# The first norm's conditioning in four column blocks, with the first projection group computed between them

### Which function is being tuned?

```python
cond = jax.nn.silu(c)                                    # c: (1, 1024)
for layer in range(2):
    mod = cond @ w_ada[layer] + b_ada[layer]             # w_ada: (1024, 6*1024), f32
    sh1, sc1, gt1, sh2, sc2, gt2 = jnp.split(mod, 6, axis=-1)
    h = rmsnorm(x, norm_gains[layer, 0]) * (1.0 + sc1) + sh1
    proj = h @ w_in[layer]      # heads, latent, indexer, pooling, gates: one wide product
    # three causal token mixers on parts of proj, three sigmoid gates, output projection
    x = x + gt1 * rmsnorm(mixer_output, norm_gains[layer, 1])
    # then h with sh2, sc2 into a dense (layer 0) or expert (layer 1) SwiGLU, and gt2
```

### What does the change do?

The two first segments are loaded in four blocks of 256 columns, all eight row tiles of a block and segment in one load, and the slots of the first 13 loads are written out. Of a block's eight row tiles TensorE multiplies three with the conditioning vector, straight from the ring, and VectorE sums the other five; TensorE adds VectorE's sum into the same bank. Block by block the result is read, the two matching pairs of column tiles of x are modulated and split, and TensorE makes the products of the first projection group for them, both token tiles, before it goes to the next block. (in, 0, 0) and (in, 0, 1) are loaded between the blocks. Later conditioning loads move by a place or two in the list. The small loads go from ScalarE's queue to SyncE's, behind its sixth load. Left out of the diff below: the declaration of two semaphores, the table of banks, and the waits before a reused sum buffer.

```diff
     KH = KD // 2
+    BY_TENSOR = 3
     F_CHUNKS = [(512 * j, min(512, FE - 512 * j)) for j in range((FE + 511) // 512)]
...
         else:
-            s = [("ada", 0, n, q) for n in range(2) for q in range(QUARTERS)] + [("in", 0, 0)]
-            for j in range(NIN):
-                if j > 0:
-                    s.append(("in", 0, j))
-                    s += [("ada", 0, n, q) for n, q in ada_beside(j - 1)]
+            block = [[("ada", 0, n, b) for n in range(2)] for b in range(KD // 2)]
+            s = block[0] + [("in", 0, 0)] + block[1] + block[2][:1] + [("in", 0, 1)] + block[2][1:] + block[3]
+            for j in range(2, NIN):
+                s.append(("in", 0, j))
+                for i in [[0], [1, 2]][j - 2] if j < 4 else [j - 1]:
+                    s += [("ada", 0, n, q) for n, q in ada_beside(i)]
             s += [("ada", 0, n, q) for n, q in ada_beside(NIN - 1)]
...
     WEIGHT_SLOTS, ADA_SLOTS = (0, 1, 2, 3), (4, 5)
+    FIRST_SLOTS = [0, 1, 2, 3, 4, 5, 0, 1, 3, 4, 1, 5, 2]
     SLOT, TURN, PREVIOUS, LANDED, taken, turns = [], [], [], [], [[] for _ in range(NS)], [0] * (2 * NS)
     for n, key in enumerate(LOADS + [("expert", i) for i in range(UNIT)]):
-        if n < 2 * QUARTERS or key[0] == "expert" or key[:2] in (("in", 1), ("br", 1), ("out", 1)):
+        if n < len(FIRST_SLOTS):
+            among = FIRST_SLOTS[n:n + 1]
+        elif key[0] == "expert" or key[:2] in (("in", 1), ("br", 1), ("out", 1)):
             among = range(NS)
...
+            if l == 0 and n < 2:
+                return 2 * q + n + 1
             return QUARTERS * (SEGS * l + n) + q + 1
...
                 eng.wait_ge(acc_done, sums_to(l, j, key[3]))
+                if l == 0 and j < 2:
+                    eng.wait_ge(by_tensor, 2 * key[3] + j + 1)
             elif kind == "in":
...
                 kind, l, j = key[:3]
-                if kind == "ada":
+                if kind == "ada" and j < 2:
+                    d = columns(s, w_ada[0], D * j + 256 * key[3], 256)
+                elif kind == "ada":
                     d = sp.dma_start(place(s, D, 2), quarter_rows(l, j, key[3]))
...
                 d.then_inc(loaded[s], 16)
-                if key == ("in", 0, 1):
+                if n == NS - 1:
+                    sp.wait_ge(zeroed, 2)
+                    for dst, src in small:
+                        sp.dma_start(dst, src, allow_slow_non_contiguous=True).then_inc(small_loaded, 16)
+                if key == ("in", 0, 2):
                     gain_row(sp, 0, 2)
...
                 return slice(HEAD * (h % 2), HEAD * (h % 2) + HEAD)
+            def block_rows(b):
+                for n in range(2):
+                    key = ("ada", 0, n, b)
+                    wait_loaded(pe, key)
+                    if n == 0:
+                        wait_free(pe, "mod", b)
+                    w, o = w_tile(key, 256), bank("mod", b)
+                    for m in range(2):
+                        for k in range(BY_TENSOR):
+                            last = mm(o[:, 2 * n + m:2 * n + m + 1], w[:, k, m * P:(m + 1) * P], cond[:, k:k + 1], (n, m, k) == (0, 0, 0), False,
+                                      skip_group_check=True)
+                    last.then_inc(by_tensor, 1)
+            def block_columns(b):
+                pe.wait_ge(acc_done, sums_to(0, 1, b))
+                for n in range(2):
+                    for m in range(2):
+                        i = 2 * n + m
+                        at = 256 * b + m * P
+                        last = mm(bank("mod", b)[:, i:i + 1], acc[:, n, at:at + P], ones[:, 0:1], False, i == 3, skip_group_check=True)
+                last.then_inc(full_of("mod", b), 1)
+            def first_group(b):
+                j = b // 2
+                w = sum(n for _, n in NATURAL[1])
+                wt = pair_tile(("in", 0, j), w, KH)
+                wait_h(0, 0, 2 * b)
+                for k in (2 * b, 2 * b + 1):
+                    kk = k - KH * j
+                    if kk < KH - 1:
+                        pe.wait_ge(first_low, (KH - 1) * j + kk + 1)
+                    else:
+                        wait_split(pe, ("in", 0, j))
+                    for t in range(TT):
+                        if k == 0:
+                            wait_free(pe, "in", 0, 1, t)
+                        last = mm3(bank("in", 0, 1, t)[:, 0:w], tokens(k, slice(t * P, (t + 1) * P)), [x[:, kk, :] for x in wt], k == 0, k == KD - 1)
+                        if k == KD - 1:
+                            last.then_inc(full_of("in", 0, 1, t), 1)
+                if b == 1:
+                    last.then_inc(half_used, 1)
...
             for l in range(DEPTH):
+                if l == 0:
+                    block_rows(0)
                 transpose_x("xT", l)
                 if l == 0:
-                    ada_seg(0, 0)
-                    ada_seg(0, 1)
-                for j in range(NIN):
+                    block_columns(0)
+                    for b in range(4):
+                        if b < 3:
+                            block_rows(b + 1)
+                            block_columns(b + 1)
+                        first_group(b)
+                for j in range(2 if l == 0 else 0, NIN):
                     if ("in", l, j) not in PIECEWISE:
...
                         act.activation(xn[:, t, :], x[:, t, :], ACT.Copy, scale=rstd[:, 0, t:t + 1]).then_inc(xn_done, 1)
-                    act.wait_ge(zeroed, 2)
-                    for dst, src in small:
-                        act.dma_start(dst, src, allow_slow_non_contiguous=True).then_inc(small_loaded, 16)
                 if l == 0:
...
                     high_part(SPLITS[0])
-                act.wait_ge(mod_ready, 2 * l + 1)
-                modulate("xT", l, 0)
-                if l == 0:
-                    high_part(SPLITS[1])
-                    high_part(SPLITS[2])
+                    for b in range(4):
+                        if b > 1:
+                            high_part(SPLITS[b - 1])
+                        if b < 3:
+                            act.wait_ge(first_mod, b + 1)
+                        else:
+                            act.wait_ge(mod_ready, 1)
+                        modulated("xT", 0, 0, b)
+                        modulated_high("xT", 0, b)
+                else:
+                    act.wait_ge(mod_ready, 2 * l + 1)
+                    modulate("xT", l, 0)
...
                 last.then_inc(acc_done, 1)
+            def block_sum(n, b):
+                key = ("ada", 0, n, b)
+                wait_loaded(dve, key)
+                o = acc[:, n, 256 * b:256 * (b + 1)]
+                w = ring[:, slot(key), :].rearrange("p (k n) -> p k n", k=KD)
+                for k in range(BY_TENSOR, KD):
+                    if k == BY_TENSOR:
+                        last = dve.tensor_scalar(o, w[:, k, :], cond[:, k:k + 1], None, ALU.mult)
+                    else:
+                        last = dve.scalar_tensor_tensor(out=o, in0=w[:, k, :], scalar=cond[:, k:k + 1], in1=o, op0=ALU.mult, op1=ALU.add)
+                    if k < KD - 1:
+                        link(last)
+                last.then_inc(acc_done, 1)
+            def block_read(b):
+                wait_full(dve, "mod", b)
+                k = slice(2 * b, 2 * b + 2)
+                dve.tensor_tensor(modc[:, 0, 0, k], bank("mod", b)[:, 0:2], bcol[:, 0, 0, k], ALU.add)
+                o = modc[:, 0, 1, k]
+                dve.tensor_tensor(o, bank("mod", b)[:, 2:4], bcol[:, 0, 1, k], ALU.add).then_inc(free_of("mod", b), 1)
+                wait_read(dve, "mod", b)
+                dve.scalar_tensor_tensor(out=o, in0=o, scalar=1.0, in1=gcol[:, 0, 0, k], op0=ALU.add, op1=ALU.mult)\
+                   .then_inc(first_mod if b < 3 else mod_ready, 1)
+            def block_low(b):
+                dve.wait_ge(hT_high, b + 1)
+                h = [x[:, 2 * b:2 * b + 2, :].rearrange("p a t -> p (a t)") for x in (hTh, hTl)]
+                dve.tensor_tensor(h[1], hraw[:, b, :], h[0].bitcast(F32), ALU.subtract).then_inc(hT_low, 1)
...
                     reduce_angles()
-                    seg_sum(0, 0, 0)
-                    for n in range(2):
-                        for q in range(QUARTERS):
-                            if (n, q) != (0, 0):
-                                seg_sum(0, n, q)
-                    for n in range(2):
-                        seg_read(0, n)
+                    block_sum(0, 0)
+                    block_sum(1, 0)
+                    for b in range(1, 4):
+                        block_sum(0, b)
+                        block_read(b - 1)
+                        block_sum(1, b)
+                        block_low(b - 1)
+                    block_read(3)
+                    block_low(3)
                 else:
                     normalize_x(5 * l)
-                modulated("xT", l, 0)
-                modulated_low(l, 0)
+                    modulated("xT", l, 0)
+                    modulated_low(l, 0)
```

(18 more changed lines are left out.)

### What does the profiler show before the change?

How to read it: one execution, slowest core, us unless ns; L and a number is a source line. 1 busy time by engine, 2 the same in 40 slices (tenths; PEclk the granted TensorE clock), 3 DMA queues, 4 the chain that set the end, 5 groups by cost and what they waited for, 6 DMA issues and landing times.

```text
span 1177.9 us, 17581 instructions
## 1 busy us (share of the span) xinstructions
PE 1091.0 (93%) x6742; PEld 967.8 (82%) x6743; DVE 812.5 (69%) x853; ACT 657.2 (56%) x706; POOL 314.4 (27%) x269
## 2 busy tenths in 40 slices
PE   2598999999999998999999699799999999999996
PEld 2488989879988996798998578799787878788885
DVE  5764886869777866336238577545588898979796
ACT  2435765553333435357664557434578777868773
POOL 1677587711000003985675100000000000000000
PEclk9999998999999998999999679899999999999998
DMA  9986586359887986454345248556589898989892
GB/s 339 355 268 223 189 282 248 108 178 349 289 313 265 334 291 214 156 182 141 114 155 179 72 170 290 196 158 204 202 309 352 291 356 294 346 305 333 317 318 89
DMA packets 138426, 287.81 MB, mean 244 GB/s; under 512 B 10084, under 2 KB 61436, under 8 KB 138108
## 3 DMA queue, kind: packets, MB, share of 16 engines
q1 hardware_dynamic: 128444, 260.43, 63.8%
q0 software_dynamic: 6832, 26.22, 6.3%
q10 hardware_dynamic: 3088, 0.28, 0.2%
HBM read 285.86 MB, written 1.05 MB: 244 GB/s over the span
## 4 chain that ended last, share of the span: by engine, by line
PE 78%; DVE 8%; POOL 5%; ACT 4%; issue 2%; DMA 2%; SPq 0%; DVEq 0%; ACTq 0%; POOLq 0%
PE ps L865 76%; POOL wl L643 4%; DVE acc L1756 3%; ACT wh L1436 1%; DMA ring<-in_w_in 1%; PE ps L1171 1%; DMA ring<-in_w_down_dense 1%; PE ps L923 1%; DVE big L1916 1%; DVE wl L643 1%; DMA bias<-in_b_ada 0%; DVE x L1932 0%; ACT xn L1627 0%; ACT big L1410 0%; POOL rstd L827 0%
## 5 line engine op out<-in xcount | busy, mean ns | idle before, releaser
L1436 ACT ACTIVATE wh<-ring 128x2048 fp32r<-128x2048 f32 (+2 forms) x144 | 262.0, 1826 | 175.9 <-DMA ring<-in_w_up_dense 34.2
L643 POOL TENSOR_TENSOR wl<-ring,wh 128x512 fp32r<-128x512 f32 (+2 forms) x192 | 258.5, 1383 | 137.4 <-ACT wh L1436 130.3
L865 PE MATMUL ps<-hTh,wl 128*128 128x256 f32 x976 | 273.8, 281 | 0.0
L643 DVE TENSOR_TENSOR wl<-ring,wh 128x2048 fp32r<-128x2048 f32 (+1 forms) x96 | 207.0, 2186 | 55.4 <-ACT wh L1436 55.4
L865 PE MATMUL ps<-hTh,wh 128*128 128x256 f32 x760 | 216.1, 284 | 1.8 <-DVE hTl L1736 1.7
L643 DVE TENSOR_TENSOR wl<-ring,whx 128x2048 fp32r<-128x2048 f32 (+2 forms) x90 | 183.1, 2050 | 45.4 <-ACT whx L1436 45.4
L865 PE MATMUL ps<-hTl,wh 128*128 128x256 f32 x760 | 213.6, 281 | 0.0
L1436 ACT ACTIVATE whx<-ring 128x2048 fp32r<-128x2048 f32 (+2 forms) x92 | 158.0, 1726 | 60.2 <-DMA ring<-in_w_gate_dense 27.4
L865 PEld LDWEIGHTS ps<-hTh,wl 128*128 128x128 f32 x976 | 187.1, 192 | 0.0
L825 POOL TENSOR_SCALAR var<-ss 128x1 f32<-128x1 f32 (+1 forms) x17 | 4.6, 269 | 554.0 <-ACT xn L1403 553.8
L865 PEld LDWEIGHTS ps<-hTh,wh 128*128 128x128 f32 x760 | 145.1, 191 | 5.1 <-issue 4.1
(11 more groups left out here) (262 smaller groups left out, 2059.4 us busy)
## 6 DMA issues: line engine op xcount, KB each, us to landing
ring<-in_w_down_moe SPq DMA_DIRECT2D x40, 1024.0 KB, 4.9
ring<-in_w_in SPq DMA_DIRECT2D x36, 1024.0 KB, 6.1
ring<-in_w_gate_moe SPq DMA_DIRECT2D x32, 1024.0 KB, 7.2
ring<-in_w_up_moe SPq DMA_DIRECT2D x32, 1024.0 KB, 6.4
ring<-in_w_ada SPq DMA_DIRECT2D x24, 1024.0 KB, 7.6
ring<-in_w_ada POOLq DMA_DIRECT2D x24, 1024.0 KB, 6.9
ring<-in_w_gate_moe SPq DMA_DIRECT2D x16, 768.0 KB, 4.5
ring<-in_w_up_moe SPq DMA_DIRECT2D x16, 768.0 KB, 4.5
```

The lines of the kernel that those rows point to most:

```text
L643: last = eng.tensor_tensor(low_of(key)[:, c], ring[:, slot(key), c], high_of(key)[:, c].bitcast(F32), ALU.subtract)
L865: return pe.matmul(o, a, b, start=start, stop=stop, **kw)
L1436: act.activation(high_of(key), ring[:, slot(key), 0:width(key)], ACT.Copy).then_inc(high, 1)
```

### How long did it take before?

| | |
|---|---|
| time, median of 3 (lowest to highest) | 1181.3 us (1181.03 to 1181.64) |
| profiled execution, its own time | 1179.78 us |
| its span in the profile | 1177.9 us |
| TensorE busy | 1091.0 us, 93% |
| VectorE busy | 812.5 us, 69% |
| ScalarE busy | 657.2 us, 56% |
| GpSimd busy | 314.4 us, 27% |
| moved by DMA | 287.81 MB, mean 244 GB/s |
| mean granted TensorE clock | 0.967 of full speed |
| chain that ended last | PE 78%, DVE 8%, POOL 5%, ACT 4%, issue 2%, DMA 2% |

### What happened to the run time?

Change in run time: +1.1%.

The change made the kernel slower: 1194.83 us median (1190.84 to 1196.62, 4 runs) against 1181.16 (1179.7 to 1181.64, 4 runs), ratio 1.0113, 95% interval 1.0085 to 1.0142.

The account below looks back on a forecast made before the run. Loads and the sums over them were taken to bound the kernel until the first projection group, TensorE nearly all the time afterwards. Group 3 some 7 us earlier, less a microsecond at slots, gave 1174.8 us, range 1168.5 to 1180.

Parts of the forecast that it names:

- TensorE's block from 55.62: TensorE's unbroken run from 55.62 us, taken as group 3's start, would begin at 47 to 50, some 7 us earlier.
- The eight conditioning and two projection slots: Loading at 385 GB/s, about 2.7 us per megabyte: these slots land by about 38 us, the third projection slot by about 41.
- The last block: Last column block of the first group, once loaded: about 3.5 us of VectorE for short sums, estimated from 1.30 per 1024 columns.
- Its own terms behind 38 us: VectorE 3.5 us, TensorE 1, read 1, modulation and split 2.5, matrix work 3; group 1 ends at about 48.
- TensorE's share: TensorE on the last block: about 1 us for sums, a quarter of 3.58, and 3 us of matrix work.
- The loads behind group 1: Loads behind the earlier TensorE block can follow, since 56 to 72 us used only a 0.73 share of the DMA engines.
- The shift: Some 7 us gained at group 3's start should reach the kernel's end, less a microsecond lost at slots.
- The way to the other side: Short sums, broken-up TensorE work at lower clock and SyncE's small loads delay group 3 to 58 or later; about 1184; slower 0.07.

### Why was the prediction wrong?

The forecast was 1174.8 us, clearly faster; the kernel took 1194.83.

**The main cause of the slowdown** is that the slot loads (1 MB each, of segments and projection weights) are issued later. SyncE issues in the order of its list, and the change put 17 small loads, 12.5 us of issuing, ahead of its seventh slot load: that load went out at 31.52 us instead of 18.77, and the DMA engines ran at 97 GB/s from 26 to 32.5 us. With the small loads back on ScalarE TensorE's long piece (24 us without a gap in the kernel before), which starts at 129.80 us in the changed kernel, started at 124.80, and the kernel took 1188.46 us (ratio to the kernel before 1.0049, for 1.0113). TensorE's granted clock from 5 to 100 us rose with that from 0.80 to 0.91 (0.98 before), so a part of these 5.0 us may come by way of the clock. The second part is the new order of slots: the load of the fifth projection slot was issued only at 57.62 us, behind a segment load that had waited 8.2 us for VectorE's sums of a later segment, and then 0.5 us more for TensorE. With it one place earlier as well, the piece started at 120.74 and the kernel took 1184.35 us. Together that is 9.1 of the 9.8 us that the changed kernel is late there (120.00 before), each read from one profiled execution, and the remaining ratio is 1.0013 (0.9978 to 1.0049).

Step by step:

- *TensorE's block from 55.62 was taken for the start of group 3, and was to come some 7 us earlier.* Wrong reading. That row is a merged piece of one source line. The copies of the results show group 1's end at 60.95 and group 3's at 71.94. A merged row of a helper's line says when the engine ran, not for which tile.
- *The eight conditioning and two projection slots were to land by 38 us, the third projection slot by 41.* This divided bytes by 385 GB/s and assumed that every load is issued in time, and it is the step that failed most. In the changed kernel the second half of the third of the four blocks landed at 41.4, the loads of the last block had been issued only by 38.3, and the third projection slot's load was issued at 46.68. Even with the small loads back on ScalarE it was issued at 39.49, when its slot came free.
- *The last block was to need about 3.5 us of VectorE.* Too small. Five short pieces take 0.35 + 2.05 = 2.4 us per segment, 4.8 us for the two, and with GpSimd at work beside them 0.49 + 4.70 = 5.2 us per segment. With the small loads back on ScalarE the last block's first half was there at 39.69, VectorE was done with both halves at 48.18, 8.5 us later, and group 1 was read at 56.94, where the forecast had its end at 48. (Its own terms behind 38 us add up to 49.)
- *TensorE's share.* The sum had 3 us of products for the last block. At 0.63 us each, 0.43 apart, twelve take 5.1 us; at 0.39, 0.23 apart, they take 2.8. Most of the first group ran at the slower pace, at a granted clock of 0.50 (1.2 GHz): so from 31.5 to 35.9, 48.4 to 52.8 and 57.3 to 63 us. And there were twenty-four: TensorE adds up the last block before it makes the third block's products. They began at 57.30, and the group was read at 65.19.
- *The loads behind group 1 were to follow, as the DMA engines had time to spare from 56 to 72 us.* The engines had the time, but SyncE did not use it: it stood at loads whose slots were not free, with later loads behind them. With the small loads back on ScalarE the DMA engines moved 107 GB/s from 54 to 60 us, and group 3 was read at 73.46, later than in the kernel before (71.94), though group 1 was 4 us earlier.
- *The shift was to reach the end.* It is all but gone before 100 us. With the fifth projection slot's load earlier and the small loads spread over ScalarE's gaps, group 1 was read 4.3 us earlier than in the kernel before, group 3 2.0 us earlier, VectorE began on group 3's columns 0.4 us later, the last load ahead of the long piece was issued at 87.40 against 86.37, and the piece started at 119.02 against 120.00. For the 2.05 us that VectorE stood before group 3's columns the profile shows no cause.
- *The way to the other side* named the small loads on SyncE, the short sums and the lower clock, at 1184 us and a chance of 0.07. The small loads were the first part of the cause, and their size was off: group 3 was to start at 58 us or later, and group 1 alone was read at 65.19. The order of the later slot loads it did not name.

The DMA rate fell too. From 5 to 26 us the kernel before, with 4 KB rows, moved 385 GB/s; with 1 KB rows as its only change it moved 322, and its long piece came 3.1 us later. The changed kernel moved 339 in that stretch. With 4 KB rows and the small loads back on ScalarE its long piece came only 0.9 us earlier than with 1 KB rows, since its slots were then not free, and at a lower granted clock (0.82 for 0.91 from 5 to 100 us). The Trainium skill, page "DMA: Bandwidth & Descriptors", section "Specifications", gives 512 bytes or more as the transfer size for line rate; the rates above differ from that for 1 KB rows, and the measurement decides.

What stays open: of the 13.7 us at the end, 9.8 are there at 129.80 us and 6.3 when the dense stage begins (265.10 for 258.80). Between the two, from 180 to 200 us, TensorE's granted clock was 1.00, where the kernel before had 0.86. The dense stage, whose code is the same, took 8.6 us longer up to VectorE's addition to x at its end (473.41 for 458.46). That is not shown to come from the change. The kernel before with nothing but the small loads moved to SyncE took 7.0 us longer there too. With the fifth slot's load earlier and the small loads spread, the dense stage began 4.2 us earlier than in the kernel before (254.56) and then took 7.8 us longer. A wait for a gate load, 10.46 us at 277.67 in the changed kernel, is not the reason either: two of the kernels that lost 6.7 and 7.0 us there have no such wait in their chains. All this is held against one profiled execution of the kernel before, which may have been a quick one.

The clock is a rival for a part of the 13.7 us as well. The changed kernel's four runs had a granted clock of 0.954 to 0.962. Of 51 runs of the kernel before, taken beside the experiments, the 28 with 0.962 or less have a median of 1184.31 us and the 15 with 0.969 or more one of 1179.46. Whether the change lowers the clock or it was chance was not settled.

### What carries over to other kernels?

Before you price a change by bytes over bandwidth, walk the issuing queue in order: for each load, when is its slot free, and what stands ahead of it. Seventeen loads of at most 32 KB cost 5.0 us here, more than 1 MB of weights (2.7 us at 385 GB/s), because they stood ahead of a load that was already free to go. Moving compute into loading time pays only if the loads behind it leave earlier, so look for the last load ahead of the next long piece of work and ask what lets it be issued.

### What did the runs show of the hardware?

**Issuing a load can take as long as moving one.** With 4 KB rows SyncE issued six 1 MB loads in 4.27 us. In the changed kernel, behind two loads with 1 KB rows, the third load, of a projection slot, took 3.98 us to issue (6.31 to 10.29), and the three after it, again with 1 KB rows, 8.56 us (10.32 to 18.88). With 1 KB rows as its only change the kernel before issued its six in 14.3 us. A small load behind them took 2.92 us to issue, and most took 0.4 to 0.6 us once the DMA engines had caught up. Short rows are not needed for that: behind the six loads with 4 KB rows the 17 small loads held SyncE even longer, 17.0 us (9.22 to 26.22). In these runs far fewer bytes could be issued ahead when the rows were short.

**VectorE's short sums go at GpSimd's pace.** Timeline of the changed kernel:

```profile
20.90 5.36 POOL L654 TENSOR_TENSOR wl<-ring,wh 128x512 fp32r<-128x512 f32 x4 [6.47 <-ACT wh L1504]
...
22.35 4.70 DVE L1845 SCALAR_TENSOR_TENSOR acc<-ring,cond,acc 128x256 f32<-128x256 f32 x4
...
27.68 2.05 DVE L1845 SCALAR_TENSOR_TENSOR acc<-ring,cond,acc 128x256 f32<-128x256 f32 x4
```

Beside GpSimd's pieces of 1.34 us (5.36 / 4) three of the four sums came 1.4 us apart, and alone 0.5 us apart. The Trainium skill, page "SBUF — State Buffer", section "Who interferes with whom", says that a VectorE instruction with two SBUF inputs contends with a GpSimd instruction that reads SBUF, over a port pair that is an exclusive lock. The trace agrees. Here three short pieces of one sum each waited so.
